# Gate products moved into the retention units of a two-layer decoder step

## What was changed

It moves the eight gate chunks of the input projection out of the steps 8 to 11 and into the retention units: unit 0 makes two chunks, units 1 to 6 one each, in pieces between the unit's own matmuls. The `raw` slots belong to the states from then on, so a gate chunk lands in the memory of `wl`, is copied to `wh`, and is split there in place; a chunk can be loaded only when the chunk two before it is used up. The transposes of v and k move between the v steps or stand by themselves before the first unit. The gated results are split into high and low parts in unit 7 and after it, since `hh` and `hl` are still the input of the gate products. Besides, `first_step` mixes high products of the second half into those of the first; squares are made earlier; the split ahead of a projection comes after the sums; a step of the up projection has its split brought forward; and at the kernel's beginning the gains load on ScalarE's queue, the taps wait for the inputs, and `hh` and `hl` are made straight from the transposed input in PSUM.

```diff
+        def gate_raw(c):
+            return vS[:, 2 + c % 2].rearrange("p r (x n) -> p (r x) n", n=CW)
+        def load_gates_and_states(e):
+            def gate(m):
+                c = FIRST_GATE + m
+                e.wait_ge(w_used, CREDIT + 2 * c - 2)
+                e.wait_ge(landed[c % 2], 16 * (c // 2) + 16)
+                e.dma_start(gate_raw(c), gate_weights(m)).then_inc(landed[c % 2], 16)
...
+            for b in (1, 0):
+                half_state(b, 0)
+                half_state(b, 1)
+            gate(0)
+            gate(1)
+            gate(2)
+            half_state(2, 0)
+            half_state(2, 1)
+            gate(3)
+            for b in range(3, DEC_B):
+                half_state(b, 0)
+                gate(b + 1)
+                half_state(b, 1)
+            gate(9)
+        def split_gate(e, m, high):
+            c = FIRST_GATE + m
+            if high:
+                e.wait_ge(landed[c % 2], 16 * (c // 2) + 32)
+                e.wait_ge(w_used, CREDIT + 2 * c - 2)
+                e.activation(wh[:, c % 2], gate_raw(c), ACT.Copy).then_inc(hi_ready, 1)
+            else:
+                e.wait_ge(hi_ready, c + 1)
+                e.tensor_tensor(wl[:, c % 2], gate_raw(c), wh[:, c % 2].bitcast(F32),
+                                ALU.subtract).then_inc(lo_ready, 1)
...
@@ first_step
+                    if half == 0:
+                        for j in range(2):
+                            pe.matmul(ps[:, FIRST_BANKS[1] + j, 0:T], wh[:, (c + 1) % 2, k, j * P:(j + 1) * P], pairs(k)[0],
+                                      start=k == 0, stop=False)
...
-            pe.wait_ge(hi_ready, g.first + 2)
-            high(1, (wh,))
...
@@ pe_odd
-            products(pe, g, normed, s("z_ready"), CREDIT, i0=9, i1=10)
...
+            for i in range(4, GATE_STEP):
+                products(pe, g, normed, s("z_ready"), CREDIT, i0=i, i1=i + 1, hook=between)
+            pe.wait_ge(s("kR_ready"), 1)
+            turn_keys(2)
+            naturals(GATE_STEP - 1)
+            pe.wait_ge(s("kR_ready"), 2)
             turn_keys(3)
...
                 sample_rows_out(n)
                 sample_outer(n, (0, 1))
+                if gate:
+                    gate_part(m, 0, 4)
                 for dt in range(2):
-                    pe.matmul(ps[:, dt, :], kR[:, c, h * RDK + dt * P:h * RDK + dt * P + P], vR[:, c, h * RDV:(h + 1) * RDV],
+                    pe.wait_ge(s("SR_new"), 8 * n + dt + 1)
+                    pe.matmul(ps[:, 2 + dt, :], kR[:, c, h * RDK + dt * P:h * RDK + dt * P + P], vR[:, c, h * RDV:(h + 1) * RDV],
                               start=True, stop=True).then_inc(s("S_ps"), 1)
+                if gate:
+                    gate_part(m, 4, 6)
                 sample_outer(n, (2, 3))
...
-                sample_outer(n, (4, 5, 6, 7))
+                if gate:
+                    gate_part(m, 6, 9)
+                sample_outer(n, (4, 5))
+                if gate:
+                    gate_part(m, 9, 12)
+                sample_outer(n, (6, 7))
+                if gate:
+                    gate_part(m, 12, 16)
+                if n == 0:
+                    gate_part(1, 0, 16)
```

More of the change, by code:

```diff
@@ L217, in build @@
         K4m = sb("K4m", [2, RH * RDK], F32R, od)
+        S1 = sb("S1", [2, RDV], F32, od)
+        S2 = sb("S2", [2, RDV], F32, od)
         ks = ExitStack()
@@ L277, in step @@
                         .rearrange("(t p) n -> p t n", p=P)
+                    if g is G["out", 1] and (i, idx) in ((0, 0), (0, 1)):
+                        continue
                     if g is G["out", 1] and (i, idx) in ((0, 2), (1, 0)):
-                        if i == 0:
-                            load_states(e)
                         for slot in (2 * i, 2 * i + 1):
@@ L288, in step @@
                     e.dma_start(raw[:, slot, 0:kn, :], src).then_inc(landed[c % 2], 16)
-            if g.steps > 2:
+            if g is G["in", 1]:
+                with e.Fori(0, GATE_STEP) as i:
+                    step(i)
+                load_gates_and_states(e)
+            elif g.steps > 2:
                 with e.Fori(0, g.steps) as i:
@@ L294, in load_weights @@
                     step(i)
[L296 to L305, removed]
+        GATE_STEP = 8
@@ new lines, in build, with gate_weights, half_state @@
+        FIRST_GATE = G["in", 1].first + 2 * GATE_STEP
+        def gate_raw(c):
+            return vS[:, 2 + c % 2].rearrange("p r (x n) -> p (r x) n", n=CW)
+        def gate_weights(m):
+            g = G["in", 1] if m < 8 else G["out", 1]
+            col = g.cols(GATE_STEP + m // 2, m % 2) if m < 8 else g.cols(0, 0)
+            r0 = 0 if m < 8 else (m - 8) * 8
+            return g.w[r0 * P:(r0 + 8) * P, col:col + CW].rearrange("(t p) n -> p t n", p=P)
+        def load_gates_and_states(e):
[4 more added lines that the diff above has]
+                e.dma_start(gate_raw(c), gate_weights(m)).then_inc(landed[c % 2], 16)
+            def half_state(b, hp):
+                if b < 2:
+                    e.wait_ge(lo_ready, CREDIT + FIRST_GATE - 2 - 2 * b + hp + 1)
+                else:
+                    e.wait_ge(s(f"SR_out{b % 2 * 2 + hp}"), 16 * (b // 2))
+                e.dma_start(states(b, hp), states_dram(a["state_retention"], b, hp)).then_inc(s(f"SR_in{b % 2 * 2 + hp}"), 16)
+            for b in (1, 0):
[12 more added lines that the diff above has]
+            gate(9)
@@ L476, in gained_high, with squares @@
                 act.activation(hh[:, t, :], xT[:, t, :], ACT.Copy, scale=gain(t)).then_inc(h_hi, 1)
+                if with_squares and t in (1, 3):
+                    squares(act, t - 1, t + 1)
             if with_squares:
-                squares(act)
-        def squares(act):
-            for t in range(DT):
+                squares(act, 4)
+        def squares(act, t0=0, t1=DT):
+            for t in range(t0, t1):
                 act.activation(sq[:, t, :], xT[:, t, :], ACT.Square).then_inc(sq_ready, 1)
@@ L570, in first_step @@
             pe.wait_ge(lo_ready, g.first + 1 + CREDIT)
+            pe.wait_ge(hi_ready, g.first + 2)
             high(0, (wh, wl))
             low(0)
-            pe.wait_ge(hi_ready, g.first + 2)
-            high(1, (wh,))
             pe.wait_ge(lo_ready, g.first + 2 + CREDIT)
@@ L719, in act_odd @@
             act.wait_ge(s("ret_in"), 48)
[L721 to L726, removed]
             run(act, g, True, nothing, 1, 4)
@@ L735, in naturals @@
                     act.activation(V4[:, e * P:(e + 1) * P], ps[:, 5 + e % 2, 2 * P:3 * P], ACT.Copy).then_inc(s("vR_ready"), 1)
[L736 to L748, removed]
             def own_keys(b):
@@ L763, in natural_keys @@
                 ins.then_inc(s("kR_ready"), 1)
[L765 to L772, removed]
+            for i in range(4, GATE_STEP - 1):
+                for idx in range(2):
+                    if idx == 0 and i > 4:
+                        naturals(i - 1)
+                    split(act, *target(g, i, idx, False), True)
+            naturals(GATE_STEP - 2)
+            for r in range(2):
+                act.wait_ge(s("k4_ps"), r + 1)
+                act.activation(K4[:, 512 * r:512 * r + 512], ps[:, KR_BANKS[r], :], ACT.Copy).then_inc(s("K4_ready"), 1)
+            natural_keys(0)
+            natural_keys(1)
+            natural_keys(2)
+            naturals(GATE_STEP - 1)
             natural_keys(3)
+            own_keys(0)
+            split_gate(act, 0, True)
+            split_gate(act, 1, True)
             def high(n):
                 h, c = UNITS[n]
+                tok = slice(c * CHUNK, (c + 1) * CHUNK)
                 act.wait_ge(s("rg_ready"), n + 1)
-                (dh, o) = (hh, 4 * h) if h < 2 else (h2h, 4 * h - 8)
-                act.activation(dh[:, o:o + 4, c * CHUNK:(c + 1) * CHUNK], rg[:], ACT.Copy).then_inc(s("rg_hi"), 1)
+                if n < 4:
+                    act.wait_ge(w_used, CREDIT + 2 * (FIRST_GATE + 8))
+                else:
+                    act.wait_ge(s("rg_lo"), n - 3)
+                dh, o = (hh, 4 * h) if h < 2 else (h2h, 4 * h - 8)
+                act.activation(dh[:, o:o + 4, tok], gS[:, 4 * h:4 * h + 4, tok], ACT.Copy).then_inc(s("rg_hi"), 1)
             for n, (h, c) in enumerate(UNITS):
-                if n:
-                    high(n - 1)
+                if n == 7:
+                    for k in range(6):
+                        high(k)
                 if c == 0:
@@ L787, in act_odd @@
                         act.wait_ge(s("S2_ready"), 2 * h)
-                    act.activation(S1[:], ps[:, 0:2, :], ACT.Copy).then_inc(s("S1_ready"), 1)
+                    act.activation(S1[:], ps[:, 2:4, :], ACT.Copy).then_inc(s("S1_ready"), 1)
+                else:
+                    for e in range(4 * h, 4 * h + 4):
+                        act.wait_ge(s("z_ready"), CREDIT + 32 + e + 1)
+                        act.activation(gS[:, e, :], gS[:, e, :], ACT.Silu).then_inc(s("silu"), 1)
```

(182 more changed lines are left out.)

85 lines of the change are left out of this document (48 added, 37 removed).

## What the kernel has to compute

```python
def odd_mixer(o, h, s_prev, pos):            # layer 1
    z = h @ w_in_odd[o]                      # 1024 -> 6144: q, k, v, g
    q, k, v, g = jnp.split(z, [nq, 2 * nq, 2 * nq + nv], axis=-1)
    q, k = rope(q, pos) * RET_DK ** -0.5, rope(k, pos)
    r, s_new = retention(q, k, v, s_prev, log_g)   # 4 heads, 256 x 512 state each
    r = (r - mean(r)) * lax.rsqrt(var(r) + EPS)
    return (jax.nn.silu(g) * r) @ w_out_odd[o], s_new

def retention_block(q, k, v, s_prev, log_g):
    scores = jnp.einsum('bihd,bjhd->bhij', q, k) * dmat
    o = jnp.einsum('bhij,bjhe->bihe', scores, v) + einsum(q, s_prev) * q_decay
    s_new = exp(log_g * L) * s_prev + jnp.einsum('bjhd,bjhe->bhde', k * k_decay, v)
    return o, s_new
```

## Where the time went without the edit

| | before |
|---|---|
| median of three runs | 1265.62 us |
| profiled execution, its own time | 1266.62 us |
| span in the profile | 1264.2 us |
| TensorE busy | 1170.3 us (93%) |
| VectorE busy | 762.6 us (60%) |
| ScalarE busy | 586.0 us (46%) |
| mean granted TensorE clock | 0.97 |
| HBM read and written | 207.5 and 25.2 MB, 184 GB/s |

### One profiled run, no edit

How to read it: one execution, slowest core, us unless ns; L and a number is a source line. 1 busy time by engine, 2 the same in 40 slices (tenths; PEclk the granted TensorE clock), 3 DMA queues, 4 the chain that set the end, 5 groups by cost and what they waited for, 6 DMA issues and landing times. The chain is left out here.

```text
span 1264.2 us, 22740 instructions
## 1 busy us (share of the span) xinstructions
PE 1170.3 (93%) x8549; PEld 1083.3 (86%) x8549; DVE 762.6 (60%) x1043; ACT 586.0 (46%) x946; POOL 249.5 (20%) x475
## 2 busy tenths in 40 slices
PE   5999999998999999799999786699999988999998
PEld 4999999788999999799998333499997888999997
DVE  3675744448888833776555676446734377888434
ACT  5446642455566544523345121055624465666433
POOL 5001001110746520000000111001003104665400
PEclk9999999998999999899999788799999989999999
DMA  9747654753455356445444889847648534554451
GB/s 206 234 137 268 203 196 161 306 175 104 135 165 165 119 168 191 166 135 166 134 139 161 283 298 321 285 144 276 223 167 307 180 115 144 166 166 137 127 161 59
DMA packets 177592, 233.72 MB, mean 185 GB/s; under 512 B 5406, under 2 KB 153258, under 8 KB 177520
## 3 DMA queue, kind: packets, MB, share of 16 engines
q1 hardware_dynamic: 159760, 170.27, 41.7%
q0 software_dynamic: 17760, 62.42, 13.8%
HBM read 207.50 MB, written 25.16 MB: 184 GB/s over the span
## 5 line engine op out<-in xcount | busy, mean ns | idle before, releaser
L329 DVE TENSOR_TENSOR wl<-raw,wh 128x2048 fp32r<-128x2048 f32 (+2 forms) x154 | 332.3, 2158 | 304.9 <-ACT wh L326 304.7
L412 PE MATMUL ps<-hh,wh 128*128 128x288 f32 x1504 | 451.8, 300 | 16.8 <-DVE wl L329 7.2
L412 PE MATMUL ps<-hl,wh 128*128 128x288 f32 x1504 | 446.6, 297 | 0.0
L412 PE MATMUL ps<-hh,wl 128*128 128x288 f32 x1504 | 445.2, 296 | 0.0
L326 ACT ACTIVATE wh<-raw 128x2048 fp32r<-128x2048 f32 (+3 forms) x154 | 277.6, 1803 | 276.6 <-PE ps L412 261.1
L412 PEld LDWEIGHTS ps<-hh,wh 128*128 128x128 f32 x1504 | 284.9, 189 | 20.7 <-issue 16.9
L412 PEld LDWEIGHTS ps<-hh,wl 128*128 128x128 f32 x1504 | 286.0, 190 | 0.0
L412 PEld LDWEIGHTS ps<-hl,wh 128*128 128x128 f32 x1504 | 285.4, 190 | 0.3
L412 PE MATMUL ps<-aH,wh 128*128 128x288 f32 x352 | 104.4, 297 | 0.0
L412 PE MATMUL ps<-aL,wh 128*128 128x288 f32 x352 | 103.8, 295 | 0.0
L412 PE MATMUL ps<-aH,wl 128*128 128x288 f32 x352 | 103.6, 294 | 0.0
(11 more groups left out here) (310 smaller groups left out, 1691.4 us busy)
## 6 DMA issues: line engine op xcount, KB each, us to landing
raw<-w_ffn_up SPq DMA_DIRECT2D x44, 1024.0 KB, 5.1
raw<-w_in_odd SPq DMA_DIRECT2D x24, 1024.0 KB, 5.2
ring<-cache_mem_k POOLq DMA_DIRECT2D x16, 1024.0 KB, 7.4
raw<-state_retention SPq DMA_DIRECT2D x16, 1024.0 KB, 7.4
out<-raw POOLq DMA_DIRECT2D x16, 1024.0 KB, 6.9
raw<-w_ffn_down SPq DMA_DIRECT2D x16, 768.0 KB, 4.8
raw<-w_in_even SPq DMA_DIRECT2D x10, 1024.0 KB, 6.8
raw<-w_ffn_down SPq DMA_DIRECT2D x16, 640.0 KB, 4.3
```

The lines of the kernel that those rows point to most:

```text
L329: e.tensor_tensor(wl[:, c % 2, 0:kn, :], src, wh[:, c % 2, 0:kn, :].bitcast(F32), ALU.subtract).then_inc(lo_ready, 1)
L412: mm = pe.matmul(out, lhsT, rhs, start=(kc == 0 and n_k == 0 and n == 0), stop=(kc == g.nk - 1 and n_k == kn - 1 and n == 2))
```

## On the chip

Faster: a run takes 2.9% less time than it did.

The changed kernel takes 1228.09 us (median of four runs, 1226.41 to 1230.01) against 1265.86 us of the kernel before in the same comparison. The ratio is 0.9705, with a 95% interval from 0.9676 to 0.9734: 37.8 us less. The forecast was 1240 us, in a range from 1222 to 1257.

A forecast was written before the change was run, and what follows sets the result against it. TensorE paces the projections; in retention it waits for VectorE and states. Savings of 18 us from merging, 4 us at the beginning and 4 us at joins sum to 26 us, giving 1240 us, range 1222 to 1257 us.

The forecast's parts named there:

- pieces of gate work fill TensorE's waits and the clock recovers: Retention units: gate pieces fill most TensorE waits and the clock should recover; 10 + 6.4 = 16.4 us of work per unit.
- the old length of this stretch: Gate steps and retention before the change: 58 us of gates plus 109 us for eight units, 167 us on the path.
- the 26 us forecast: Whole kernel: total saving, from 18 us in gates and retention, 4 us at the beginning and 4 us at joins.
- the joins: Joins, where TensorE idles some microseconds and its clock falls to 0.50: five at under 1 us each give 4 us.
- the beginning: Kernel start, TensorE nearly idle in 15 to 20 us waiting for the first splits: the shorter chain returns about 4 us.
- A merged unit: Retention unit with gate products inside: 16.4 us of TensorE work, expected to take 17.5 us; eight units 140 us.
- The 9 us added for exposed transposes and late splits: Around the merged units: once-hidden transposes of v and keys stand alone and late splits lengthen the end, some 9 us.
- The rival: Retention units: low-part weights arrive late behind states waiting for stores; units 21 us, kernel about 1275 us; slower given 0.06.
- The estimate that the added weights fit the DMA: Retention units: 7 to 9 MB more weights add 23 to 30 us of traffic, at most about 139 us, inside 140.

## Afterwards

### Why the forecast held in direction and range, and came out too small

**The main cause** is the merging. The gate steps had taken 57.1 us between the v products and the retention, and the retention units 121.0 us. Now 5.4 us of transposes stand alone and the units with the gates in them take 142.9 us: 29.8 us of the 39.5 us by which the profiled span shortened. With the merging alone undone the kernel took 1256.07 us, against 1228.09 us with it; by the ratios to the kernel before, 0.990 and 0.9705, that is 25 us.

**Why units grew by 21.9 us for 51 us of work.** The 384 gate matmuls cost 0.132 us each at full clock (189 fill 25 us), 50.8 us together. TensorE was busy for 87.1 us of the 121.0 before and for 124.5 of the 142.9 after; less the gates at that price, the units' own products now take 73.7 us. So 13.4 us came from those products running faster (mean granted clock 0.83 before, 0.97 after, at full level in units 0 to 6 and lower only in the last unit, which has no gates), and 15.5 us from idle time, which fell from 33.9 to 18.4 us: 50.8 - 13.4 - 15.5 = 21.9 us. The largest part of the 13.4 us is seen in the products that read a state, which stood behind the waits for it (listed by line, shapes and count: busy us, mean ns, idle time before), in the kernel before and then after:

```profile
L1284 PE MATMUL ps<-raw,QM 128*32 128x512 f32 x128 | 23.8, 882 | 13.9 <-DMA raw<-state_retention 13.9
L1367 PE MATMUL ps<-raw,QM 128*32 128x512 f32 x128 | 15.4, 598 | 0.0
```

The wait for states, 13.9 us before, fell to nothing. The new order of the loads alone does not remove it: with the same loads but seven eighths of the gate products left out it was 12.2 us. The forecast argued just this: pieces of gate work fill TensorE's waits and the clock recovers. Of the waits it is almost only the one for states that was filled: all waits for VectorE were 19.7 us before and 16.8 us after, the 4.1 us for the low part of a gate chunk included. The Trainium skill, "Perfetto Trace Analysis", section "Optimization Strategy", says that where the most contended engine changes over time, interleaving the stretches can help; the trace agrees, since a stretch with TensorE busy for 56.1 us of 57.1 and 152 GB/s of DMA was laid over one with TensorE busy for 72% and 288 GB/s, and the two became 29.8 us shorter.

**The products are close to free where they are.** With half of them left out, the units took 142.8 us in place of 142.9, and TensorE's waits for VectorE at the states' updates grew from 7.3 to 26.6 us. With seven eighths left out they took 151.4 us: not shorter, with a clock of 0.83 and 12.2 us of waits for states. With three quarters of the state stores left out as well, they took 132.1 us. Each of the three is a single execution. So under TensorE's own pace lie two others that are nearly as long: the way of a state out of its slot and the next one into it, and the strict turns of TensorE and VectorE at two PSUM banks. Which share of the 132.1 us is the turns and which the lower clock (0.91) was not separated.

**The step of the sum that failed** is the old length of this stretch, gate steps and retention together. The forecast priced it at 58 us of gates plus eight units of 13.6 us, 167 us. But 13.6 us is the mean distance of the starts of units, and the eighth unit has no next one: it lasted 26.3 us up to the first product of the output projection, because the last normalization, transpose, gating and split lie behind it. The old stretch was 178.1 us. The new one was forecast at 149 us and measured 148.3 us. So the saving was 29.8 us and not 18 us. That is 11.8 us of the 13.5 us by which the span shortened beyond the 26 us forecast; the joins gave 3.0 us more than their price and the beginning 1.3 us less.

**A merged unit** was forecast at 17.5 us. That was near the average, 17.9 us, and not right unit by unit: unit 0 with two chunks took 24.6 us, unit 1 19.2 us, units 2 to 6 15.3 to 16.4 us, the last 20.6 us. The 9 us added for exposed transposes and late splits were 5.4 us for the transposes, and the last unit, splits and tail included, became 5.7 us shorter and not longer. So it is partly luck that the new stretch came within 1 us of its forecast: the units took 2.9 us more than the 140 us priced, and what was added to them 3.6 us less.

**The joins** were priced at five times under 1 us, 4 us in all. Only three changed, those whose projection begins with the reordered first step, by 3.0, 2.4 and 1.6 us: 7.0 us. With only that first step as before, 4.4 us of the 7.0 went away in the trace and the kernel took 1231.81 us (by the ratios to the kernel before, 0.9703 and 0.9705, the times do not tell the two apart); what makes the remaining 2.6 us (earlier squares, later splits, or the up projection's earlier split) was not tried. The long gap ahead of such a step, 4.28 us, is the same before and after; the change fills the short one behind it, about 0.5 us at each join. The rest of the 4.4 us is time at a lower granted clock behind that gap, and whether the order of the products causes it was not shown.

**The beginning** was priced at 4 us and gave 2.7 us: the first product starts at 17.8 us in place of 20.9 us, still held by the last part of the input's split.

**The rival** said that gate weights would come late behind states that wait for stores, with units of 21 us. Late gate weights show in the first two units alone: TensorE waited 1.6 us in unit 0 and 2.6 us in unit 1 for a gate chunk's low part, and with three quarters of the store traffic gone unit 1 shortened from 19.2 to 17.0 us while units 2 to 6 stayed. The estimate that the added weights fit the DMA held: its share in the units is 0.85 after and 0.82 before.

### What to carry to other kernels

Before pricing a loop of stages by the distance of their starts, read the last stage to the first instruction behind it; here that was 26.3 us against 13.6. A full stretch of TensorE laid into one that waits costs its work minus the idle time and minus what a lower clock had cost the host stretch: read both, they were 15.5 and 13.4 us of 50.8 here. And do not expect a unit to shorten when its visible work is taken out: halving the gate products changed 142.9 us to 142.8.

### What the runs showed of the hardware that was not expected

Work taken away from TensorE made what was left of it slower. From all to half to an eighth of the gate products, each of the two a single execution, the mean granted clock of the stretch went from 0.97 to 0.91 to 0.83. That it would fall below 0.9 with an eighth was expected; that the stretch would not become shorter, 142.9 to 142.8 to 151.4 us, was not. TensorE's busy time less 0.132 us for each gate matmul left in went from 73.7 to 84.0 to 94.3 us, though the number of the other products was the same. Part of this is the gate matmuls themselves, which no longer kept that price: those of the activations' low part had mean records of 294, 325 and 332 ns. Of the units' own products, the outer products that update the states went from 445 to 459 to 501 ns and those that read a state from 598 to 598 to 810 ns, so with half of the gates the slower time lay in a part of them only.
